# A mixer and a 32-expert layer on one core: idle products on TensorE, the expert output biases moved into one product at the end, and a new order of early and late work

## The diff under test

Idle products, whose results no one reads, are put on TensorE: 21 of zeros at the start, 12 while the first rows are gathered, 5 between those rows' transposes and the first biases. The second chunk of mixer weights comes, and is split, in two halves. In `EARLY` the tile `FK + 1` stands ahead of level 0 and each later level one place further back; two exponentials move behind tile `FQ + 1`; `LATE` has `up 6` ahead of the last gate tile. The down bias leaves the experts: per expert four bias products and four small transfers are left, and at the end a table of each token's gate per expert, made in the last turn, is multiplied by the split bias rows into the banks of the final sum. In the last turn one weight chunk's low part is made after the activation, the activation's transposes stand inside the down products, and the final sum's first part stands ahead of the wait for the last rows. GpSimd prepares its scatter indices ahead of the wait for the rows.

The diff without declarations of buffers and semaphores, changes of counts that follow from them, and blank lines:

```diff
@@ -79,10 +79,10 @@
-EARLY = [("mt", SMALL), ("mt", GQ), ("mt", GK), ("decay", 0), ("mt", FQ), ("mt", FQ + 1), ("mt", FK), ("level", 0),
-         ("mt", FK + 1), ("level", 1), ("tok", 0), ("tok", 1), ("level", 2), ("tok", 2), ("tok", 3), ("level", 3),
-         ("tok", 4), ("tok", 5), ("level", 4), ("tok", 6), ("tok", 7), ("level", 5), ("mt", MQ), ("level", 6),
-         ("mt", MQ + 1), ("level", 7), ("mt", MK), ("mt", MK + 1), ("carry", 0), ("tok", 8), ("carry", 1), ("tok", 9),
+EARLY = [("mt", SMALL), ("mt", GQ), ("mt", GK), ("decay", 0), ("mt", FQ), ("mt", FQ + 1), ("mt", FK), ("mt", FK + 1),
+         ("level", 0), ("tok", 0), ("tok", 1), ("level", 1), ("tok", 2), ("tok", 3), ("level", 2), ("tok", 4), ("tok", 5),
+         ("level", 3), ("tok", 6), ("tok", 7), ("level", 4), ("mt", MQ), ("level", 5), ("mt", MQ + 1), ("level", 6),
+         ("mt", MK), ("level", 7), ("mt", MK + 1), ("carry", 0), ("tok", 8), ("carry", 1), ("tok", 9),
@@ -91,7 +91,8 @@
 for q in range(3):
-    LATE += [("gate", 12 + 4 * q + i) for i in range(4)] + [("up", 2 * q + 2), ("up", 2 * q + 3)]
+    gates = [("gate", 12 + 4 * q + i) for i in range(4)]
+    LATE += gates[0:3] + [("up", 6), gates[3], ("up", 7)] if q == 2 else gates + [("up", 2 * q + 2), ("up", 2 * q + 3)]
@@ -464,14 +475,13 @@
-                for b in range(6):
+                for b in range(4):
...
                         continue
-                    g = b % 4
...
                         bias_of[bass.ds(of, 1), :, b * 512:b * 512 + 512].rearrange("e q n -> (e q) n")
-                    sp.dma_start(bias_row[32 * g:32 * g + 3, b // 4, :], src).then_inc(w.bias_in, 16)
+                    sp.dma_start(bias_row[32 * b:32 * b + 3, :], src).then_inc(w.bias_in, 16)
@@ -480,7 +490,11 @@
                     sp.wait_ge(m_lo, c - RAW_MIX + 1)
-                sp.dma_start(raw[s][:, :], wmix[c]).then_inc(mix_in[s], 16)
+                if c == 1:
+                    sp.dma_start(raw[1][:, 0:D], wmix[1][:, 0:D]).then_inc(half_in, 16)
+                    sp.dma_start(raw[1][:, D:CW], wmix[1][:, D:CW]).then_inc(mix_in[1], 16)
+                else:
+                    sp.dma_start(raw[s][:, :], wmix[c]).then_inc(mix_in[s], 16)
@@ -545,7 +559,9 @@
             for to, src in ((ln2g[:, :], ln2_g), (ln2b[:, :], ln2_b)):
-                sp.dma_start(to, src.partition_broadcast(P)).then_inc(ln2_in, 16)
+                sp.dma_start(to, src.partition_broadcast(P)).then_inc(end_in, 16)
+            for q in range(3):
+                sp.dma_start(b_in[q * E:q * E + E, :], b_moe[:, 2 * D:3 * D]).then_inc(end_in, 16)
@@ -594,14 +610,17 @@
                 if ks[0] == 0:
-                    weights(c)
+                    if mt == GQ:
+                        pe.wait_ge(early_lo, 6)
+                    else:
+                        weights(c)
...
                     if mt == SMALL:
-                        pe.wait_ge(x_lo, k // 2 + 1)
+                        pe.wait_ge(early_lo, k // 2 + 2)
@@ -669,6 +688,13 @@
+            def keep_running(n, lhs, rhs):
+                for _ in range(n):
+                    pe.matmul(bank[0][:, :], lhs, rhs, start=True, stop=True)
+            pe.wait_ge(early_lo, 1)
+            keep_running(21, zeros[:, 0:P], zeros[:, :])
@@ -832,8 +858,7 @@
             def bias(b, start):
-                g = b % 4
-                pe.matmul(bank[b][:, :], ones_b[32 * g:32 * g + 3, :], bias_row[32 * g:32 * g + 3, b // 4, :],
+                pe.matmul(bank[b][:, :], ones_b[32 * b:32 * b + 3, :], bias_row[32 * b:32 * b + 3, :],
@@ -851,14 +876,14 @@
-            def down(q, s):
-                for k2 in range(2):
+            def down(q, s, parts=range(2)):
+                for k2 in parts:
...
                     for b in range(2):
-                        pe.matmul(bank[4 + b][:, :], ah, w_hi[s][:, cols[b]], start=False, stop=False)
+                        pe.matmul(bank[4 + b][:, :], ah, w_hi[s][:, cols[b]], start=k == 0, stop=False)
@@ -883,7 +908,16 @@
                             pe.wait_ge(first.tr_lo, e * 4 + 3)
+                            if not start:
+                                pe.wait_ge(first.y_copied, e)
                         split_ready(e, j)
+                        if last_one and j == CPE - 1:
+                            down(j - 10, j % 4, (0,))
+                            pe.wait_ge(first.act_ready, 2 * E)
+                            pe.wait_ge(first.tr_lo, 4 * E - 1)
+                            transposes4(first, bank[6], act[1], 0)
+                            down(j - 10, j % 4, (1,)).then_inc(first.used, 1)
+                            continue
@@ -898,14 +932,10 @@
                     if j == 8:
-                        pe.wait_ge(first.bias_in, 96 * E if last_one else e * 96 + 128)
+                        pe.wait_ge(first.bias_in, 64 * E if last_one else e * 64 + 96)
                         pe.wait_ge(first.glu_read, e * 2 + 1)
-                        if not start:
-                            pe.wait_ge(first.y_copied, e)
...
                             bias(b, start=b < 2)
-                        for b in (4, 5):
-                            bias(b, start=True)
@@ -920,13 +950,18 @@
                 if last_one:
-                    pe.wait_ge(first.act_ready, 2 * E)
-                    pe.wait_ge(first.tr_lo, 4 * E - 1)
-                    transposes4(first, bank[6], act[1], 0)
...
                         split_ready(E, j)
-                        down(j - 2, j % 4).then_inc(first.used, 1)
+                        if j == 4:
+                            down(2, 0).then_inc(first.used, 1)
+                            continue
+                        down(3, 1, (0,))
+                        pe.wait_ge(g_lo, 1)
+                        for t in range(TT):
+                            last = transpose(bank[7][0:3 * E, t * P:(t + 1) * P], g_parts[:, t, :].bitcast(F32))
+                        last.then_inc(gT_done, 1)
+                        down(3, 1, (1,)).then_inc(first.used, 1)
@@ -967,12 +1002,14 @@
             pe.wait_ge(route_ready, 1)
+            keep_running(12, ident_b, cst_b[:, 0:4 * P])
+            pe.wait_ge(route_ready, 2)
+            n = pe.value_load(n_extra[0:1, 0:1], min_val=0, max_val=MAX_EXTRA)
...
                 transposes4(first, bank[7 - h], x_rows, 512 * h)
+            keep_running(5, ident_b, cst_b[:, 0:4 * P])
             turns_of(pe, turn)
-            pe.wait_ge(route_ready, 2)
-            n = pe.value_load(n_extra[0:1, 0:1], min_val=0, max_val=MAX_EXTRA)
@@ -985,16 +1022,24 @@
+            def end_matmul(t, h, lhs, rhs, start=False, stop=False):
+                return pe.matmul(bank[2 * END_PAIR[t] + h][:, :], lhs, rhs[:, 512 * h:512 * h + 512], start=start, stop=stop)
+            pe.wait_ge(b_lo, 1)
+            pe.wait_ge(gT_read, 1)
             for t in range(TT):
-                pe.wait_ge(acc_in[t], 16)
-                if t == 0:
-                    pe.wait_ge(token_ready, 1)
-                    pe.wait_ge(first.y_copied, E)
                 for h in range(2):
-                    b = bank[2 * END_PAIR[t] + h]
-                    cols = slice(512 * h, 512 * h + 512)
-                    pe.matmul(b[:, :], ident, end_x[t][:, cols], start=True, stop=False)
-                    pe.matmul(b[:, :], to_token[:, t, :], y_last[:, cols], start=False, stop=True).then_inc(end_sum, 1)
+                    if t or h == 0:
+                        end_matmul(t, h, g_T[:, t * P:(t + 1) * P], b_parts, start=True)
+                    if t == 0 and h == 0:
+                        end_matmul(t, 1, g_T[:, t * P:(t + 1) * P], b_parts, start=True)
+                    if h == 0:
+                        pe.wait_ge(acc_in[t], 16)
+                    end_matmul(t, h, ident, end_x[t])
+                    if t == 0 and h == 0:
+                        pe.wait_ge(token_ready, 1)
+                        pe.wait_ge(first.y_copied, E)
+                    end_matmul(t, h, to_token[:, t, :], y_last, stop=True).then_inc(end_sum, 1)
@@ -1004,6 +1049,12 @@
+                if c == 1:
+                    act_e.wait_ge(half_in, 16)
+                    A(w_hi[1][:, 0:D], raw[1][:, 0:D], ACT.Copy).then_inc(early_hi, 1)
+                    act_e.wait_ge(mix_in[1], 16)
+                    A(w_hi[1][:, D:CW], raw[1][:, D:CW], ACT.Copy).then_inc(m_hi, 1)
+                    return
@@ -1075,8 +1126,6 @@
                     A(f_log[:, :], f_log[:, :], ACT.Ln, bias=1.0).then_inc(log_ready, 1)
-                    ratio_exp(0)
-                    ratio_exp(1)
@@ -1099,6 +1148,9 @@
                 after(kind, n)
+                if kind == "mt" and n == FQ + 1:
+                    ratio_exp(0)
+                    ratio_exp(1)
@@ -1137,10 +1189,10 @@
                 else:
+                    if n == KT - 1:
+                        high(W_OUT + 2)
...
                     A(merged_hi[:, n, :], mix_acc[n % 2][:, :], ACT.Copy).then_inc(merged_hi_ready, 1)
-                    if n == KT - 2:
```

(78 more changed lines are left out.)

## The computation

```python
def mixer(x, w_in, ...):
    (fq, fk, fv, ff, gq, gk, gv, ga, gr, mq, mk, mv, gates) = jnp.split(x @ w_in, SPLIT_POINTS, axis=-1)
    y_fox = forgetting_attention(...)
    y_gla = head_rms_norm(gated_linear_attention(...), gla_norm_g) * jax.nn.silu(gr)
    y_moba = block_sparse_attention(...)
    up = jnp.einsum('bsnc,ncd->bsnd', jnp.stack([y_fox, y_gla, y_moba], axis=2), w_branch)
    merged = jnp.sum(jax.nn.sigmoid(gates.reshape(B, S, N_BRANCH, D_MODEL)) * up, axis=2)
    return merged @ w_out

def moe(x, w_router, b_router, w_gu, b_gu, w_dn, b_dn):
    top_v, top_i = lax.top_k(x2 @ w_router + b_router, TOP_K)
    gates = jax.nn.softmax(top_v, axis=-1)
    ...
        h = xb @ w_gu[e] + b_gu[e]
        gate = jnp.minimum(h[:, 0::2], SWIGLU_LIMIT)
        upv = jnp.clip(h[:, 1::2], -SWIGLU_LIMIT, SWIGLU_LIMIT)
        act = (upv + 1.0) * (gate * jax.nn.sigmoid(SWIGLU_ALPHA * gate))
        return act @ w_dn[e] + b_dn[e]
    ...
    y_assign = yb[dest] * sorted_gate[:, None]
    return jnp.zeros((T, D), x.dtype).at[sorted_tok].add(y_assign)

x = layer_norm(ALPHA * x + mixer(x, ...), ln1_g, ln1_b)
x = layer_norm(ALPHA * x + moe(x, ...), ln2_g, ln2_b)
```

## Where the time went without the edit

| what | before |
|---|---|
| median of 3 runs | 1601.69 us |
| the profiled execution's time | 1601.48 us |
| its span in the trace | 1599.7 us |
| busy: PE, DVE, ACT, POOL | 1543.4, 1330.3, 1025.1, 400.8 us |
| one expert's turn, 1017.60 to 1053.00 us: PE, DVE, ACT busy | 35.40, 34.24, 27.03 us |
| the chain that ended last: PE, DVE, ACT, issue | 89%, 6%, 3%, 1% of the span |
| largest waits of PE: first input's low part, first gathered rows | 9.9, 6.4 us |

### Profiler output for the unedited kernel

The page is one execution under the profiler, slowest core; times in us unless marked ns, Lnnn a source line. Parts: engine busy times, 40 slices in busy tenths (PEclk is TensorE's granted clock), DMA queues, the critical chain, the costliest instruction groups (busy, mean ns, idle before and its releaser), DMA issues.

```text
span 1599.7 us, 22312 instructions
## 1 busy us (share of the span) xinstructions
PE 1543.4 (96%) x7488; PEld 1242.4 (78%) x7488; DVE 1330.3 (83%) x1150; ACT 1025.1 (64%) x895; POOL 400.8 (25%) x310
## 2 busy tenths in 40 slices
PE   7899999999699999999999999999999999999996
PEld 5678777877578888888888788888888888888883
DVE  4654445455679999999999999999999999999996
ACT  4433455231367777777777777777777777777771
POOL 3000000000114334333333443333334333333430
PEclk9999999999699999999999999999999999999998
DMA  8122112237299999999999999999999999999953
GB/s 309 54 80 79 53 54 82 102 108 295 93 378 401 407 402 387 374 385 382 383 383 383 375 378 374 382 379 382 386 380 369 380 377 379 386 385 382 372 173 116
DMA packets 76401, 477.04 MB, mean 298 GB/s; under 512 B 12745, under 2 KB 14233, under 8 KB 23321
## 3 DMA queue, kind: packets, MB, share of 16 engines
q1 hardware_dynamic: 66136, 451.81, 71.8%
q0 software_dynamic: 10224, 24.68, 6.6%
HBM read 463.78 MB, written 23.67 MB: 305 GB/s over the span
## 4 chain that ended last, share of the span: by engine, by line
PE 89%; DVE 6%; ACT 3%; issue 1%; DMA 1%; SPq 0%; POOL 0%; ACTq 0%; POOLq 0%; DVEq 0%
PE bank L847 15%; PE bank L849 14%; PE bank L851 14%; PE bank L861 7%; PE bank L862 7%; PE bank L864 7%; PE bank L582 5%; PE bank L584 5%; PE bank L583 5%; PE bank L587 4%; PE bank L836 1%; PE bank L701 1%; ACT w_hi L1011 1%; DVE scoreT L1337 1%; PE bank L723 1%
## 5 line engine op out<-in xcount | busy, mean ns | idle before, releaser
L1450 DVE TENSOR_TENSOR w_lo<-raw,w_hi 128x2048 fp32r<-128x2048 f32 x384 | 865.5, 2285 | 43.6 <-ACT w_hi L1149 42.3
L1149 ACT ACTIVATE w_hi<-raw 128x2048 fp32r<-128x2048 f32 x384 | 731.5, 1913 | 112.4 <-PE bank L851 106.2
L847 PE MATMUL bank<-w_hi,xe_hi 128*128 128x512 f32 x1024 | 412.9, 403 | 1.8 <-DVE w_lo L1450 1.8
L849 PE MATMUL bank<-w_lo,xe_hi 128*128 128x512 f32 x1024 | 400.9, 391 | 0.0
L851 PE MATMUL bank<-w_hi,xe_lo 128*128 128x512 f32 x1024 | 317.0, 391 | 0.0
L847 PEld LDWEIGHTS bank<-w_hi,xe_hi 128*128 128x128 f32 x1024 | 193.1, 189 | 52.4 <-issue 16.0
L1718 POOL COPY six_now<-row_ix 128x1 int32 (+1 forms) x31 | 64.2, 2070 | 661.2 <-ACT y_sb L1187 661.2
L851 PEld LDWEIGHTS bank<-w_hi,xe_lo 128*128 128x128 f32 x1024 | 192.8, 188 | 42.1
L849 PEld LDWEIGHTS bank<-w_lo,xe_hi 128*128 128x128 f32 x1024 | 193.3, 189 | 36.3
L861 PE MATMUL bank<-w_hi,aT_hi 128*128 128x512 f32 x512 | 200.1, 391 | 1.5 <-DVE aT_lo L1516 1.5
L862 PE MATMUL bank<-w_lo,aT_hi 128*128 128x512 f32 x512 | 199.8, 390 | 0.0
(11 more groups left out here) (225 smaller groups left out, 1778.3 us busy)
## 6 DMA issues: line engine op xcount, KB each, us to landing
raw<-in_wexp SPq DMA_DIRECT2D x384, 1024.0 KB, 7.7
raw<-in_wmix SPq DMA_DIRECT2D x29, 1024.0 KB, 4.8
bias_row<-bias_scratch SPq DMA_DIRECT2D x192, 3.0 KB
xT_in<-in_xT SPq DMA_DIRECT2D x4, 512.0 KB, 7.4
x<-in_x SPq DMA_DIRECT2D x1, 2048.0 KB, 7.7
x_scratch<-x SPq DMA_DIRECT2D x4, 512.0 KB, 5.2
end_x<-acc_scratch SPq DMA_DIRECT2D x4, 512.0 KB, 5.0
out<-ln_t SPq DMA_DIRECT2D x4, 512.0 KB, 2.6
```

Source lines behind the costliest of these rows:

```text
L847: pe.matmul(banks[b][:, :], xe_hi[:, k, :], w_hi[s][:, cols[b]], start=half == 1 and k == 0, stop=False)
L849: pe.matmul(banks[b][:, :], xe_hi[:, k, :], w_lo[s][:, cols[b]], start=False, stop=False)
L1149: A(w_hi[j % 4][:, :], raw[j][:, :], ACT.Copy).then_inc(first.hi, 1)
L1450: TTO(w_lo[j % 4][:, :], raw[j][:, :], w_hi[j % 4][:, :].bitcast(F32), ALU.subtract)\
```

## Timing with the edit

Run time went down by 0.94%.

The changed kernel takes 1585.79 us, the median of 4 runs (1584.98 to 1590.26); the kernel before takes 1601.58 us (1601.43 to 1603.52). The ratio is 0.9906, with a 95% interval of 0.9893 to 0.9918: 15.8 us less. The profiled execution took 1586.6 us, its span is 1584.8 us.

A forecast was written before the change was run, and what follows sets the result against it. TensorE was taken to bound the kernel nearly everywhere, so savings count where it gets shorter or waits ahead of it go. Terms of 2.5, 4, 1.5, 3, 6 and 4.5 us sum to 21.5 us: 1580 us, range 1571 to 1590.

The forecast's parts named there:

- Start: First tiles: idle products raise the clock and the halved weight load lets the second tile follow at once, 2.5 us.
- Early order: 25 to 60 us: one more tile ahead of the first level and later exponentials take back about 4 us of TensorE idling.
- Late order: Mixer's late work: the reordered last merge tiles may give 1.5 us.
- Gather: 420 to 450 us: twelve and five idle products let the first expert's products run at full clock, 3 us.
- Experts: Expert loop: four biases fit side by side, saving two of six, 0.2 us a turn, 6 us over 31 turns.
- End: Last turn and final sums: subtraction off the activation's path, full clock, first sums done early; gate products mostly beside; 4.5 us.
- The forecast's rival: Idle products start late at half clock, delaying first tile some 4 us, first expert 2: 1607 us; chance of slower 0.03.

## Looking back

### Why the prediction held in most of its terms and failed at the end

The forecast was 1580 us with 1571 to 1590 as its range, a gain of 21.5 us; 1585.8 us came out, a gain of 15.8 us. That the total came this near is in part luck: the other terms together missed by 9.3 us, and the early order made up for 2.2 us of it by an effect of the clock that its term did not hold. The main cause of the measured gain is that TensorE waits less, and runs less of its work at half clock, ahead of the expert loop: 10.3 of the 14.9 us between the two traces are gained before the first expert's second bias products, and 6.2 of these by the early order alone. The second cause is the loop, 5.3 us.

- **Start, forecast 2.5 us: 2.85 us, right.** The forecast had idle products raise the clock, so that the first tile ends by the time the first half of the second tile's weights is ready, and so it came: products that had followed one another at 0.43 us follow at 0.23. Without any idle products the decay's product came 2.65 us later, and the halved load alone was worth only 0.2 us; the idle products with the load left whole were not run. Of the six executions profiled with the same 21 products, two (a pause of 2.36 and of 2.75 us before the first input) lost 1.7 us of it, as the clock fell in the pause.
- **Early order, forecast 4 us: 6.2 us, under-sized.** One more projection tile ahead of the first level hides VectorE's masked copies. With the old order back, the wait of 4.17 us at the second level and the 6.2 us were back. The forecast counted idle time alone, and of that 3.5 us went, near its 4. The other 2.8 us are the clock: behind the 4.17 us it was 0.50 (58.9 to 62.9 us before), and in the changed kernel it was 1.00 from the decay's product to the first attention scores.
- **Late order, forecast 1.5 us: it cost 1.0 us, wrong.** The order has one more product of the merge ahead of the last gate tile, and the three waits around the last merge tiles did sum to 3.8 us in place of 4.4. But behind the last of them the clock was 0.50 (353.6 to 356.9 us), as around that place in all six executions profiled with this order, and before it did not fall there. With the old order put back the stretch was 1.0 us shorter.
- **Gather, forecast 3 us: 2.2 us.** With the idle products the clock was 1.00 in the first turn, in place of 0.88 before, as forecast, and TensorE's busy time in it fell by 2.7 us (20.5 to 17.9 us). Without them the gather's stretch and the first turn took 2.3 us more together. What is missing from the 3 us is mostly a new wait of 0.76 us for the first expert's bias rows, a small transfer that landed 15.6 us after its issue, while the weights were being loaded (DMA share 1.01).
- **Experts, forecast 6 us: 5.3 us, right in mechanism.** With two more bias products in every turn, and no more transfers, the mean turn took 35.28 us, as before the change (the 35.4 us that the forecast used is a little long), in place of 35.11: over the 31 turns 5.2 us. The size was put a little too high, at 0.2 us a turn. VectorE, at 34.2 us a turn, did not take the saving back.
- **End, forecast 4.5 us faster: 0.8 us slower. This is the step that failed.** The forecast counted the shorter path to the last activation, and that came: the last rows were copied 2.0 us earlier in relation to the last expert's biases, and the last down products ran at a clock of 1.00 (1547 to 1557 us) where it had been 0.83 (1564 to 1574 us before). It took the first part of the final sum as done by then, and the sums behind as running at full clock. Instead TensorE stood still 2.23 us for a branch of 4.0 us around blocks that this input does not use, which the new waits inside the last down product had uncovered, and then ran the sum's first products at a clock of 0.59. With the branch taken out it was 44.6 us from the last expert's biases to the end, in place of 48.3, and 2.9 us less than before the change. Of the 3.6 us, some 2.0 are the pause (46.7 us in an execution with the branch where the clock held), some 1.6 the clock. The 2.9 us are still short of the 4.5, so the term was also too large by 1.6 us without the branch; the eight added gate products, the rival cause, which the forecast put beside this work, are some 0.45 us of that by two single executions, and the rest stays open.

The profile before did hold the branch, but hidden: it ran from 1570.40 to 1574.11 us, while products stood in the queue as long, and behind it TensorE waited for the copy of the last rows (1.45 us), so no wait named it. The Trainium skill, "Runtime: NRT & Kernel Launch", section "Instruction fetch mechanics", says that a taken branch to a target outside the fetched pages stalls until the target page has come. This case agrees in part: in all seven profiled executions with the branch a 16 KB packet of the instruction queues begins inside it (at 1556.06 us in the changed kernel, for 0.95 us), and without the branch no such packet came in that stretch. Which engine the packet is for the trace does not tell, and it ends 1.5 us ahead of the branch's end (1558.51 us), so what fills the rest of the 4.0 us stays open.

The forecast's rival, 1607 us by idle products that hold up the work (its 6 us on 1601.7 give nearer 1608), did not come: the 12 products ended 1.18 us ahead of the rows, the 21 ended 1.89 us ahead of the input.

### What to carry to other kernels

Before a wait is put into the last work ahead of a branch, look at what the queue hid: the branch starts when the last waiting instruction goes, not when the engine runs dry, and its price was 4 us here. Work that is moved off an engine's loop and behind such a point stands in the open there: the eight gate products, which took the down bias out of the loop, cost some 0.45 us at the end, against 5.2 us saved in the loop. The price of a long wait is more than the wait: behind 4.17 us of it the products ran at half clock, 2.8 us more. Idle products are worth their place only as far as they reach: they have to end close to the arrival of the data, and how much they leave open differed from one execution to the next (1.03 to 2.75 us ahead of the first input).

### What the runs showed of the hardware that was not expected

- In executions of programs that differ in little, the granted clock differed after pauses of much the same length. At the start it held after four pauses of 1.03 to 2.18 us and fell after 2.36 and 2.75 us (the same 21 idle products took 6.01 to 7.65 us); in the final sum it held after 1.93 and 2.17 us and was down (0.57 to 0.66) after 1.95, 2.15, 2.23 and 2.29 us. A fall at the start or in the attention cost 1.7 us, one at the end some 1.6 us. Four runs of the changed kernel spread from 1584.98 to 1590.26 us, more than one such fall; the slowest was not profiled, but its granted clock over the whole is the lowest of the four (0.989, and 0.992 in the two fastest).
- Four bias products of three rows each, on different groups of rows, took 0.33 us of the chain, and six took 0.54: in the kernel before, the first four start within 10 ns of each other (1023.03 to 1023.04 us), and the other two, which lie on the row groups of the first two, 0.22 us behind (1023.26 us). The Trainium skill, "TensorE: Matmul & The Clock Gate", section "Part 3: Packing small matmuls — row/col tiling", says that products at different row positions overlap; these rows agree. So what went with two of the six was a second pass: 0.17 us a turn.
